# The low part of every weight tile: an adding DMA in place of GpSimd's subtraction

## The edit

ScalarE writes the rounding of the tile into the high part, as before, and the rounding of the negated tile into the low part. An adding DMA, issued from GpSimd's queue, then adds the landed tile to the low part. Since one semaphore can't count several such DMAs in flight, each ring buffer and each kept buffer has its own. The landing area is free for the next load when the adding DMA is done. The scratch for the descriptors of DMAs issued by GpSimd grows from 64 to 512 bytes a partition.

```diff
+        def low_of(t):
+
+            if t[0] == W_RX:
+                return rx_low[t[1]], 16
+            if t[0] == W_OUT2:
+                return out2_low[t[1]], 16
+            return ring_low[RING_AT[t] % N_RING], 16 * (RING_AT[t] // N_RING + 1)
...
                 if before:
-                    s.wait_ge(w_lo, before[-1] + 1)
+                    s.wait_ge(*low_of(TILES[before[-1]]))
...
-                    pe.wait_ge(w_lo, AT[(kind, g)] + 1)
+                    pe.wait_ge(*low_of((kind, g)))
...
-                a.activation(split_of(t)[:, 0], land[LAND_OF[i]], ACT.Copy).then_inc(w_hi, 1)
+                a.activation(split_of(t)[:, 0], land[LAND_OF[i]], ACT.Copy)
+                a.activation(split_of(t)[:, 1], land[LAND_OF[i]], ACT.Copy, scale=-1.0).then_inc(w_neg, 1)
...
-                hi = split_of(TILES[i])
-                g.wait_ge(w_hi, i + 1)
-                g.tensor_tensor(hi[:, 1], land[LAND_OF[i]], hi[:, 0].bitcast(F32), ALU.subtract).then_inc(w_lo, 1)
+                done, _ = low_of(TILES[i])
+                g.wait_ge(w_neg, i + 1)
+                g.dma_start(split_of(TILES[i])[:, 1].bitcast(F32), land[LAND_OF[i]], accum_op=ALU.add).then_inc(done, 16)
...
-    nc = bacc.Bacc("TRN2", target_bir_lowering=False, num_devices=NCORES, dynamic_dma_scratch_size=64)
+    nc = bacc.Bacc("TRN2", target_bir_lowering=False, num_devices=NCORES, dynamic_dma_scratch_size=512)
```

More of the change, by code:

```diff
@@ L298, in hybrid_layer @@
         ada_dve, ada_pe = sem("ada_dve"), sem("ada_pe")
-        w_hi, w_lo = sem("w_hi"), sem("w_lo")
+        w_neg = sem("w_neg")
+        ring_low = [sem(f"ring_low{i}") for i in range(N_RING)]
+        rx_low = [sem(f"rx_low{i}") for i in range(GT)]
+        out2_low = [sem(f"out2_low{i}") for i in range(GT)]
         h_mod, h_ready, h_hi, h_lo = sem("h_mod"), sem("h_ready"), sem("h_hi"), sem("h_lo")
@@ L540, in _ @@
             for g in range(GT):
-                pe.wait_ge(w_lo, AT[(W_RX, g)] + 1)
+                pe.wait_ge(*low_of((W_RX, g)))
                 columns(ps[:, g, 0:WIN + RG_K], (W_RX, g), x_split[WINDOW], PAD - RG_L, WIN + RG_K).then_inc(rx_mm, 1)
             for g in range(GT):
-                pe.wait_ge(w_lo, AT[(W_RG, g)] + 1)
+                pe.wait_ge(*low_of((W_RG, g)))
                 pe.wait_ge(u_out, 3 + g // 2)
@@ L634, in _ @@
             for k in range(GT):
-                pe.wait_ge(w_lo, AT[(W_OUT, k)] + 1)
+                pe.wait_ge(*low_of((W_OUT, k)))
                 for tt in OUT_TILES:
@@ L643, in _ @@
                         pe.wait_ge(rg_lo, 2 * (k - GT + 1))
-                        pe.wait_ge(w_lo, AT[(W_OUT2, k - GT)] + 1)
+                        pe.wait_ge(*low_of((W_OUT2, k - GT)))
                     mm = out_part(k, tt)
@@ L664, in down @@
                 pe.wait_ge(act_lo, p + 1)
-                pe.wait_ge(w_lo, AT[(W_DOWN, p)] + 1)
+                pe.wait_ge(*low_of((W_DOWN, p)))
                 w = split_of((W_DOWN, p))
@@ L684, in _ @@
                 for s in range(2):
-                    pe.wait_ge(w_lo, AT[(W_UP, s * NP + p)] + 1)
+                    pe.wait_ge(*low_of((W_UP, s * NP + p)))
                     if p >= 2:
@@ L825, in _ @@
             gates_out(3)
-            a.wait_ge(w_lo, AT[(W_OUT, 0)])
+            a.wait_ge(*low_of((W_RG, GT - 1)))
             first_tap(SLOT0 + 1, [0, 1])
```

## The program it belongs to

```python
def _mixer(...):
    cv_l, cg_l, rx_l, rg_l = _in_proj(h_lat, w_in)
    ...
    y_rg_l = (hl_f + hl_b).astype(h_lat.dtype) * jax.nn.gelu(rg_l)
    y_cv_l = _conv_group(cv_l, cg_l, conv_w, conv_b, conv_ln_g, conv_ln_b)
    out_lat = jnp.concatenate([y_cv_l, y_rg_l], axis=-1) @ w_out

def _conv_ffn(h, rows, cols, w_up, dw_w, dw_b, w_down):
    z = h @ w_up
    z = _dwconv2d(z.reshape(bsz, rows, cols, -1), dw_w, dw_b).reshape(bsz, t, -1)
    u, g = jnp.split(z, 2, axis=-1)
    return (u * jax.nn.gelu(g)) @ w_down

x = _layer_norm(DEEPNORM_ALPHA * x + g1 * mix_lat, ln1_g[l], ln1_b[l])
ffn_lat = _conv_ffn(_modulate(x, sh2, sc2), rows, GRID_W, ffn_up[l], ffn_dw[l], ffn_dw_b[l], ffn_down[l])
x = _layer_norm(DEEPNORM_ALPHA * x + g2 * ffn_lat, ln2_g[l], ln2_b[l])
```

## Baseline

| | |
|---|---|
| median of 3 runs | 757.29 us (756.21 to 760.17) |
| profiled execution, span of the slowest core | 754.1 us |
| cores, spans | 751.0 to 754.1 us |
| TensorE (matmul) busy | 603.5 us, 80% |
| VectorE busy | 679.3 us, 90% |
| ScalarE busy | 339.6 us, 45% |
| GpSimd busy | 446.0 us, 59% |
| DMA | 95.04 MB, mean 126 GB/s |
| chain that ended last | VectorE 66%, TensorE 9%, GpSimd 8%, issue 8%, DMA 5%, ScalarE 2% |

### Profiler output for the unedited kernel

The page is one execution under the profiler, slowest core; times in us unless marked ns, Lnnn a source line. Parts: engine busy times, 40 slices in busy tenths (PEclk is TensorE's granted clock), DMA queues, the critical chain, the costliest instruction groups (busy, mean ns, idle before and its releaser), DMA issues.

```text
span 754.1 us, 8342 instructions; the slowest of 8 cores (751.0 to 754.1 us)
## 1 busy us (share of the span) xinstructions
PE 603.5 (80%) x2998; PEld 514.6 (68%) x2998; DVE 679.3 (90%) x934; ACT 339.6 (45%) x561; POOL 446.0 (59%) x224
## 2 busy tenths in 40 slices
PE   7889896294877788759839895988898898989770
PEld 3169896174877678746627495978888798889650
DVE  1469999998999999796998869999999999999987
ACT  1243425047758757647502634444353434434420
POOL 0036968572995969932531757767767675555432
PEclk9999898696998999869969998999999999999975
DMA  8958442020142551028813442342433433332401
GB/s 250 332 185 270 176 145 82 0 90 24 43 149 66 194 169 56 29 66 272 273 33 121 167 162 90 112 140 85 139 113 112 140 98 127 123 128 84 140 1 56
DMA packets 23625, 95.04 MB, mean 126 GB/s; under 512 B 2720, under 2 KB 2848, under 8 KB 21280
## 3 DMA queue, kind: packets, MB, share of 16 engines
q1 hardware_dynamic: 22576, 90.83, 36.1%
q10 hardware_dynamic: 1008, 3.67, 1.6%
HBM read 93.44 MB, written 1.05 MB: 125 GB/s over the span
## 4 chain that ended last, share of the span: by engine, by line
DVE 66%; PE 9%; POOL 8%; issue 8%; DMA 5%; ACT 2%; SPq 1%; DVEq 0%; POOLq 0%; ACTq 0%
DVE work L1361 35%; DVE work L1048 10%; DMA work<-x_win 4%; DVE work L1126 3%; POOL work L1425 3%; PE ps L627 3%; PE ps L502 3%; POOL x L1437 3%; DVE work L1061 3%; DVE work L1083 3%; DVE work L1104 2%; PE ps L590 1%; DVE work L1345 1%; DVE x L1349 1%; POOL work L1443 1%
## 5 line engine op out<-in xcount | busy, mean ns | idle before, releaser
L1405 POOL TENSOR_TENSOR ring<-work,ring 128x1024 fp32r<-128x1024 f32 x82 | 237.9, 2914 | 179.9 <-ACT ring L702 179.5
L1361 DVE SCALAR_TENSOR_TENSOR work<-work 128x256 f32<-128x256 f32 x352 | 276.6, 853 | 7.1 <-ACT work L932 7.1
L502 PE MATMUL ps<-x,ring 128*128 128x384 f32 (+1 forms) x1344 | 248.7, 345 | 11.7 <-POOL ring L1405 8.6
L502 PEld LDWEIGHTS ps<-x,ring 128*128 128x128 f32 x1344 | 243.7, 193 | 16.2 <-POOL ring L1405 9.6
L502 PE MATMUL ps<-x,keep 128*128 128x260 f32 (+2 forms) x864 | 121.2, 304 | 26.7 <-DVE work L1061 20.4
L502 PEld LDWEIGHTS ps<-x,keep 128*128 128x128 f32 x864 | 118.5, 203 | 29.4 <-issue 21.4
L670 PE MATMUL ps<-ring,x 128*128 128x512 f32 x264 | 82.3, 473 | 36.2 <-DVE x L1349 32.0
L702 ACT ACTIVATE ring<-work 128x1024 fp32r<-128x1024 f32 x82 | 85.9, 1052 | 53.5 <-PE ps L502 26.4
L1048 DVE SCALAR_TENSOR_TENSOR work<-work,pars 128x384 f32<-128x384 f32 x100 | 101.5, 1065 | 0.8
L670 PEld LDWEIGHTS ps<-ring,x 128*128 128x128 f32 x264 | 59.2, 231 | 56.2 <-DVE x L1349 30.1
L575 PE MATMUL ps<-work 128*128 128x256 f32 (+2 forms) x176 | 49.5, 441 | 31.7 <-DVE work L1061 17.1
(11 more groups left out here) (142 smaller groups left out, 581.4 us busy)
## 6 DMA issues: line engine op xcount, KB each, us to landing
work<-w_up SPq DMA_DIRECT2D x44, 512.0 KB, 3.3
work<-w_ada SPq DMA_DIRECT2D x32, 512.0 KB, 5.7
work<-w_mix SPq DMA_DIRECT2D x24, 512.0 KB, 5.0
work<-w_down SPq DMA_DIRECT2D x22, 512.0 KB, 3.3
work<-x_slot SPq DMA_DIRECT2D x8, 1040.0 KB, 5.9
work<-w_ada SPq DMA_DIRECT2D x8, 1024.0 KB, 19.0
work<-gate ACTq DMA_DIRECT2D x7, 512.0 KB, 3.7
work<-rows SPq DMA_DIRECT2D x2, 1024.0 KB, 5.8
```

Of the source, the lines that this page charges most:

```text
L502: mm = pe.matmul(dst, w[:, a, k * P:(k + 1) * P], x[:, b, k, lo:lo + n], start=k == 0 and i == 0, stop=k == KT - 1 and i == 2)
L1361: v.scalar_tensor_tensor(out=y[p % 2][s], in0=shifted, scalar=tap_w[:, p, s, k:k + 1], in1=y[p % 2][s], op0=ALU.mult, op1=ALU.add).then_in ...
L1405: g.tensor_tensor(hi[:, 1], land[LAND_OF[i]], hi[:, 0].bitcast(F32), ALU.subtract).then_inc(w_lo, 1)
```

## A guess before measuring

With VectorE relieved, adding DMAs passing one after another were to bound the feed-forward stage at 15 us a pair: +33 us, less 17 in the convolution, plus 12 of ring-buffer waits, giving +28 and 785 us, range 705 to 880.

## Measured

New time over old: 1.161, so slower.

The changed kernel took 881.02 us (median of 4 runs, 876.86 to 913.15) against 757.77 us, a ratio of 1.161 (95% interval 1.156 to 1.165): 16% slower. The longest of the four, 913.15 us, had one die at a lower granted clock, and the ratio leaves it out. The profiled execution of its slowest core spans 880.5 us.

A forecast was written before the change was run, and what follows sets the result against it.

The forecast's parts named there:

- An add takes 5 us from one start to the next: Weight tiles' adding DMAs: 3.1 us of data, 5 us with the start; one after another, 15 us a pair, +33 us.
- The data part: Adding DMA: time to move 512 KB with two reads, tile and destination, estimated at 3.1 us.
- VectorE sets the pace because GpSimd's subtractions block it; the change removes this: Feed-forward stage: four taps beside subtractions take 8.12 us; without them at most 2.0 us a pair, 44 us over 22 pairs.
- Less 17 us in the convolution: Window convolution: VectorE pays for the same overlap, 1.22 us a tap; some 15 to 20 us could come back.
- 12 more for the ring buffers: Other stages: longer waits for the four ring buffers, some 12 us added.
- ScalarE's second rounding fits: ScalarE: a second 1.05 us rounding per tile, about 3.2 us a pair, fits but delays its other work.
- The strongest way to the other side: the adds overlap, about 710 us: Whole kernel: adds overlap, TensorE's floor holds and both gains arrive, about 710 us; faster was given 0.37.
- TensorE's floor: Feed-forward stage: TensorE's up products 8.5 us and down product 3.0 us, 11.5 us a pair, bound it once VectorE is relieved.

## Afterwards

### Why the prediction was wrong

The forecast was slower, 785 us in a range of 705 to 880; the kernel took 881.02 us, just above it, with 123 us of loss where 28 were forecast. The mechanism, adds that pass one after another for want of descriptor scratch, was named rightly as probable; its price was far too low. The step that failed is the price of one add, 5 us from one start to the next and so 15 us a pair: it was 6.2 us, and 17.6 us a pair.

- **The main cause.** With 512 bytes of descriptor scratch a partition only one adding DMA is in flight, so the weight tiles pass one by one. Raising the scratch to 768 bytes, and changing nothing else, took the kernel from 881.0 to 728.2 us, 0.958 of the kernel before (0.952 to 0.963). Making each add wait for the one before, with the 768 bytes kept, brought 874.6 us. With a plain copy in place of the add and the 512 bytes kept, at least two copies were in flight, and the kernel took 690.0 us (one run). In the changed kernel's feed-forward stage GpSimd's adds leave 6.2 us apart (median), each when the one before has landed and 11.2 us (median) after its own tile was rounded; with 768 bytes that is 0.4 us. Of the idle time ahead of the adds 320 us are called "issue", a wait for which the profile has no releaser.
- **"An add takes 5 us from one start to the next": too low, and the step that missed by most.** It is 6.2 us. The data part was even over-estimated (3.1 us; 27.4% of 880.5 us over 90 tiles is 2.7). What was too small is the rest of the way from issue to landing, put at 1.9 us: an add lands 5.9 us (median) after its issue, 3.2 us more than its data part, beside plain loads that share the engines, and the next one leaves 0.2 to 0.3 us later. The Trainium skill, DMA: Bandwidth & Descriptors, Anatomy of one DMA — SWDGE (gpsimd) path, gives 2.0 us plus bytes over 436 GB/s for a DMA of GpSimd; that is 3.2 us for a copy of 512 KB and, as an estimate with both reads counted, 4.4 us for an add. The shortest landings here were 2.9 us for the copy and 4.5 us for the add, near those figures; the medians were 5.0 us (the copy in place of the add) and 5.9 us (the changed kernel). From the first to the last tap of the feed-forward stage the kernel took 100.8 us more, 4.6 us a pair, where 33 us, 1.5 us a pair, were forecast.
- **"VectorE sets the pace because GpSimd's subtractions block it; the change removes this": right.** The longest tap of the feed-forward stage fell from 2674 to 487 ns. The prediction counted at most 44 us there and 17 in the convolution. The kernel without any add took 667.5 us, about 90 us under the one before: 42 us between the first and the last tap, and 45 us ahead of them, 29 of these by the end of the convolution's taps. Two of its cores had a lower clock, 0.91 in the feed-forward stage; on a core at 0.99 there it was 58 us between the first and the last tap, more than the 44 counted. The Trainium skill, SBUF — State Buffer, Who interferes with whom, says that a VectorE instruction with two SBUF inputs contends with a GpSimd instruction that reads SBUF. The trace agrees: in one pair of the kernel before, the four taps beside the subtractions took 8.12 us together, three of them about 2.6 us each, one for each subtraction, while the median tap took 0.47 us.
- **"Less 17 us in the convolution": wrong sign.** In the changed kernel that stage has a tile about every 9 us, because the two landing areas are held until an add has landed. The loads of the modulation weights run beside them, and the engines were busy 76% of the stretch from 60 to 110 us. The convolution's taps ended at 261.5 us instead of 233.1. With 768 bytes they ended at 234.5 us, without the adds at 204.3. The stages between won back some 16 us, so that the feed-forward stage's first tap came 11.9 us late; the prediction had that part 5 us early (17 us less in the convolution, 12 more for the ring buffers).
- **The end was left out.** Five down tiles come after the last up tiles, and they too pass one at a time. The last tap is followed by 37.5 us instead of 23.8.
- **"ScalarE's second rounding fits": right.** Alone, in the kernel before, it made 758.5 us against 758.9, ratio 0.9996 (0.9975 to 1.0017).
- **"The strongest way to the other side: the adds overlap, about 710 us": a fair account of another kernel.** With 768 bytes, where two adds are in flight, it is 728 us. TensorE's floor does not hold there: the DMA engines are busy 97% of the feed-forward stage; with 1024 bytes they are busy 100%, and the time is the same, 728.7 us. The floor was reached only without the adds, at 11.1 us a pair from the first to the last tap, on two cores with TensorE busy all the time.

So the change moves the work from a port that VectorE needs to a queue that was kept too short. It was the depth of the queue, not the idea, that cost 16%. With the queue deep enough the kernel is still 61 us above the one without adds, and the DMA engines, by their share, are the next limit.

Not measured: how deep the scratch must be exactly. It lies above 512 and at most at 768 bytes for two adds of 512 KB, by the runs. That an add fills it sooner than a copy because it also reads its destination was argued from the engines' time and the length of the issue row; the descriptors were not counted.

### What to carry to other kernels

Before a DMA of GpSimd's queue goes into a loop, ask how many can be in flight. If its starts are spaced by its landing time, and the idle time before it is put down to "issue", look at the descriptor scratch first: 256 bytes a partition were worth 153 us here. Price such a DMA twice, once by landing time (if they go one at a time) and once by its share of the 16 engines beside all other traffic (if they overlap): here 6.2 us against 2.7 us a tile. And look at the longest instruction of a group beside its mean: a mean of 0.85 us was here a mix of 0.47 and 2.6 us, and the long ones stood beside another engine's subtractions. Taking these away was worth 42 us from the first to the last tap of one stage. Last, a releaser that the profile names is the latest event and need not be the operand: here the rounding that an add needed had ended 11 us earlier.

### What the hardware showed that was not expected

- An add costs the 16 engines 2.74 us for 512 KB from SBUF to SBUF, a copy over the same path 1.35 us, 2.0 times, with the same 144 packets each; the instruction's row on GpSimd lasts 0.88 us for the add and 0.54 us for the copy.
- GpSimd's wait for room in its descriptor scratch has no row of its own. In the feed-forward stage of the changed kernel it was put down to "issue" or to a rounding, though the tile's own rounding had ended 11.2 us (median) earlier.
- Without the adds the eight cores split in the stretch from 400 to 640 us: two had TensorE busy 240.00 of 240 us at a granted clock of 0.91, six had it busy 229 to 232 us at 0.99 to 1.00, and these ended 14 to 18 us sooner. With the copies all eight had 0.99 or 1.00 there, with TensorE busy 235 to 238 us. Why two cores had the lower clock stays open.
